# The join of two transformer blocks: extra TensorE multiplies around the last inner rows, one ScalarE table for squares and roots, tiles handled one by one

**Profile.** The page is one execution under the profiler, slowest core; times in us unless marked ns, Lnnn a source line. Parts: engine busy times, 40 slices in busy tenths (PEclk is TensorE's granted clock), DMA queues, the critical chain, the costliest instruction groups (busy, mean ns, idle before and its releaser), DMA issues.

```text
span 1702.7 us, 19449 instructions
## 1 busy us (share of the span) xinstructions
PE 1616.8 (95%) x7479; PEld 1306.7 (77%) x7479; DVE 1346.1 (79%) x1041; ACT 1197.6 (70%) x932; POOL 240.3 (14%) x170
## 2 busy tenths in 40 slices
PE   6999987999999999999999999999998999999998
PEld 5877865877877877877877877877866877778886
DVE  4476698899999999999999999999997235765343
ACT  4354356888888888888898898898875356663232
POOL 1402038131120120120120120121020000000000
PEclk9999988999999999999999999999999999999999
DMA  8412277999999999999999999999993312113211
GB/s 290 133 50 74 87 290 290 388 408 412 414 410 414 411 411 413 410 412 407 408 414 407 408 415 407 402 417 397 406 350 117 124 50 70 55 56 124 93 69 50
DMA packets 96191, 483.66 MB, mean 284 GB/s; under 512 B 14517, under 2 KB 16237, under 8 KB 46944
## 3 DMA queue, kind: packets, MB, share of 16 engines
q1 hardware_dynamic: 81696, 459.50, 67.3%
q0 software_dynamic: 10480, 18.17, 4.2%
q10 hardware_dynamic: 3920, 4.72, 0.8%
HBM read 475.91 MB, written 22.99 MB: 293 GB/s over the span
## 4 chain that ended last, share of the span: by engine, by line
PE 75%; DVE 12%; ACT 7%; issue 4%; DMA 1%; SPq 0%; DVEq 0%; ACTq 0%; POOLq 0%
PE PS L557 66%; ACT WH L1073 5%; DVE low L1426 4%; PE PS L799 3%; DVE WL L1426 3%; PE PS L1008 1%; DVE eu L1772 1%; DVE eu L1777 1%; PE PS L1020 1%; PE PS L813 1%; DVE hl L1763 1%; DMA xg<-h2d,tok 1%; PE PS L589 1%; PE PS L669 0%; PE PS L1001 0%
## 5 line engine op out<-in xcount | busy, mean ns | idle before, releaser
L1073 ACT ACTIVATE WH<-land 128x2048 fp32r<-128x2048 f32 x210 | 396.7, 1912 | 140.7 <-PE PS L557 140.0
L1073 ACT ACTIVATE WH<-ring 128x2048 fp32r<-128x2048 f32 x218 | 411.6, 1912 | 93.5 <-PE PS L557 86.3
L1426 DVE TENSOR_TENSOR low<-ring,WH 128x2048 fp32r<-128x2048 f32 x194 | 437.3, 2286 | 24.7 <-ACT WH L1073 23.7
L1426 DVE TENSOR_TENSOR WL<-land,WH 128x2048 fp32r<-128x2048 f32 x190 | 427.6, 2285 | 22.0 <-ACT WH L1073 21.3
L557 PE MATMUL PS<-WH,xh 128*128 128x512 f32 x512 | 162.7, 399 | 2.6 <-DVE low L1426 1.8
L2117 POOL DMA_INDIRECT accd<-ys,lists x28 | 59.9, 2138 | 742.5 <-ACT ys L1263 733.8
L557 PE MATMUL PS<-WH,hh 128*128 128x512 f32 x512 | 148.6, 392 | 0.0
L557 PE MATMUL PS<-WH,xs 128*128 128x512 f32 x512 | 144.0, 404 | 0.0
L557 PE MATMUL PS<-WH,xl 128*128 128x512 f32 x512 | 137.2, 390 | 0.0
L1426 DVE TENSOR_TENSOR WL<-ring,WH 128x2048 fp32r<-128x2048 f32 x24 | 54.8, 2289 | 81.7 <-ACT WH L1073 81.7
L557 PEld LDWEIGHTS PS<-WH,xs 128*128 128x128 f32 x512 | 98.2, 195 | 20.0
(11 more groups left out here) (434 smaller groups left out, 2957.2 us busy)
## 6 DMA issues: line engine op xcount, KB each, us to landing
land<-in_w_up_dram SPq DMA_DIRECT2D x71, 1024.0 KB, 9.2
ring<-in_w_down_dram SPq DMA_DIRECT2D x71, 1024.0 KB, 9.7
ring<-in_w_gate_dram SPq DMA_DIRECT2D x66, 1024.0 KB, 9.6
land<-in_w_gate_dram SPq DMA_DIRECT2D x62, 1024.0 KB, 10.2
ring<-in_w_up_dram SPq DMA_DIRECT2D x57, 1024.0 KB, 9.3
land<-in_w_down_dram SPq DMA_DIRECT2D x57, 1024.0 KB, 9.4
ring<-in_w_in_dram SPq DMA_DIRECT2D x19, 1024.0 KB, 12.1
land<-in_w_in_dram SPq DMA_DIRECT2D x13, 1024.0 KB, 5.4
```

Source lines behind the costliest of these rows:

```text
L1073: A.activation(WH[buf[n]], lands[spot[n]], ACT.Copy).then_inc(s_hi, 1)
L1426: V.tensor_tensor(WLn[n], lands[spot[n]], WH[buf[n]].bitcast(F32), SUB).then_inc(s_lo, 1)
```

**Starting point.**

| | us |
|---|---|
| median of 3 runs (1703.56 to 1708.95) | 1703.58 |
| profiled execution | 1704.04 |
| its span in the trace | 1702.7 |
| TensorE busy in the span (7479 multiplies) | 1616.8 |
| VectorE busy | 1346.1 |
| ScalarE busy | 1197.6 |
| GpSimd busy | 240.3 |

**Computes.**

```python
    y_buf = lax.map(expert_block, (x_buf, block_expert)).reshape(P, D)
    y_buf = y_buf * gate_buf[:, None].astype(y_buf.dtype)
    out = jax.ops.segment_sum(y_buf, tok_buf, num_segments=T + 1)[:T]
...
        x = x + moe_ffn(h, ...)
    return rmsnorm(x, normf_g)
...
        h = rmsnorm_2(x, norm_g)
        proj = jnp.einsum('bsd,de->bse', h, w_in[l])
        q, k, v, z_a, u_b, v_b, z_b, g_a, g_b = jnp.split(proj, pts, axis=-1)
```

**Patch.** Four edits.

1. **Inner rows.** `tensor_hold(bank, times)` is new: `times` multiplies of 512 columns over all 128 rows, of a weight part that has been there for long, into a bank that is rewritten afterwards; nothing reads their result. Three go ahead of the last expert's turns, seven behind. The bias product of tile 1 leaves this place: its first half goes to the start of `tensor_join`, its second between the `yh` and the `yl` products of tile 0.
2. **Table.** The root over one number that makes ScalarE load the root's table moves from the end of the experts, ahead of the branch, to the start of `scalar_join` behind it.
3. **Tiles one by one.** `combined` is cut in two (`gained` is the gain and the epsilon), `squares` too (`root3` is the second square and the root). Both engines now go tile by tile, each tile's addition and first square ahead of the tile before's end. On TensorE one unit of the projection stands between a tile's products and the next tile's turn: turn 0, v(0) first unit, turn 1, v(0) second unit, v(1) first unit, turn 2, and so on.
4. **Split.** Piece `second` + 2 is split behind all four tiles.

```diff
             if e == E:
                 tensor_down_bias(0)
+                tensor_hold(6, 3)
                 tensor_turn_mid(E - 1)
-                tensor_down_bias(1)
+                tensor_hold(2, 7)
...
-    def tensor_down_bias(j):
+    def tensor_down_bias(j, halves=(0, 1)):
...
-        for hf in range(2):
+        for hf in halves:
             mm(PS[:, 2 * j + hf, :], GtT[:, j], bd[:, 512 * hf:512 * hf + 512], True, True)
+
+    def tensor_hold(bank, times):
+        P.wait_ge(s_lo, n_d[E - 1, 0] + 1)
+        P.wait_ge(s_tl, t_rows[E - 1] + 1)
+        for _ in range(times):
+            mm(PS[:, bank, :], foldw, WH[buf[n_d[E - 1, 0]]][:, 0], True, True)
...
-    def tensor_v2(c):
-        mul = by_token(h3, l3)
+    def tensor_v2(c, kh):
         P.wait_ge(s_tall_lo, 8 + 2 * c + 2)
-        for kh in range(2):
-            unit(n_v2 + kh, kh, c, 2, mul)
+        unit(n_v2 + kh, kh, c, 2, by_token(h3, l3))

     def tensor_join():
+        tensor_down_bias(1, (0,))
         P.wait_ge(s_last, 3)
         P.wait_ge(s_ys, E)
         tensor_last(0, yh, False)
-        tensor_last(1, yh, False)
+        tensor_down_bias(1, (1,))
         P.wait_ge(s_last, 4)
         tensor_last(0, yl, True)
+        tensor_last(1, yh, False)
         tensor_last(1, yl, True)
         for j in (2, 3):
             tensor_down_bias(j)
             tensor_last(j, yh, False)
             tensor_last(j, yl, True)
         tensor_turn3(0)
-        tensor_turn3(1)
-        tensor_v2(0)
-        tensor_turn3(2)
-        tensor_v2(1)
-        tensor_turn3(3)
-        tensor_v2(2)
-        tensor_v2(3)
+        for c in range(4):
+            tensor_v2(c, 0)
+            if c < 3:
+                tensor_turn3(c + 1)
+            tensor_v2(c, 1)
...
-        A.activation(st[:, 28:29], C[:, EPS5:EPS5 + 1], ACT.Sqrt)
         high(second + 1)
         scalar_out(E - 1)

     def scalar_join():
+        A.activation(st[:, 28:29], C[:, EPS5:EPS5 + 1], ACT.Sqrt)
...
         squares(0)
-        squares(1)
-        keep_turned(0, 16, h3, join_banks)
-        keep_turned(1, 18, h3, join_banks)
+        root3(0)
+        for j in range(1, 4):
+            squares(j)
+            keep_turned(j - 1, 14 + 2 * j, h3, join_banks)
+            root3(j)
+        keep_turned(3, 22, h3, join_banks)
+        A.activation(st[:, 24:28], st[:, 8:12], ACT.Sqrt, scale=1.0 / D, bias=C[:, EPS5:EPS5 + 1]).then_inc(s_root, 1)
         high(second + NS - 1)
-        squares(2)
-        keep_turned(2, 20, h3, join_banks)
-        squares(3)
-        A.activation(st[:, 24:28], st[:, 8:12], ACT.Sqrt, scale=1.0 / D, bias=C[:, EPS5:EPS5 + 1]).then_inc(s_root, 1)
-        keep_turned(3, 22, h3, join_banks)
...
         combined(0)
-        combined(1)
-        twice_normed(0)
-        twice_normed(1)
-        low_turned(0, 16, h3, l3, join_banks)
-        combined(2)
-        low_turned(1, 18, h3, l3, join_banks)
-        low(second + NS - 1)
-        twice_normed(2)
-        combined(3)
-        low_turned(2, 20, h3, l3, join_banks)
+        gained(0)
+        for j in range(1, 4):
+            combined(j)
+            twice_normed(j - 1)
+            gained(j)
+            low_turned(j - 1, 14 + 2 * j, h3, l3, join_banks)
         twice_normed(3)
         low_turned(3, 22, h3, l3, join_banks)
+        low(second + NS - 1)
```

More of the change, by code:

```diff
@@ L1302, in squares, with root3 @@
             A.activation(JK3, X[:, j], ACT.Square, accum_out=st[:, 8 + j:9 + j]).then_inc(s_sq, 1)
+        def root3(j):
             A.wait_ge(s_gain, j + 1)
@@ L1832, in combined @@
         def combined(j):
-            i = j % 2
             V.wait_ge(s_bm, j + 1)
@@ L1836, in combined, with gained @@
             V.tensor_tensor(X[:, j], PS[:, 2 * j:2 * j + 2, :].rearrange("p b f -> p (b f)"), X[:, j], ADD).then_inc(s_cr, 1)
+        def gained(j):
+            i = j % 2
             V.wait_ge(s_cr, j + 1)
```

**Forecast.** Transfers and VectorE bound it up to the last expert; from 1267.6 to 1326.4 us one chain of work does. 4.3 us won by the first turn, 8.2 by the second projection: 1704.04 - 8.2 = 1695.8 us, range 1693.5 to 1699.5.

**Outcome.** Faster: a run takes 0.51% less time than it did.

| | before | changed |
|---|---|---|
| median of 8 runs each | 1703.57 (1703.02 to 1708.95) | 1695.47 (1693.51 to 1698.98) |
| profiled execution | 1704.04 | 1695.58 |
| its span | 1702.7 | 1694.3 |

The ratio is 0.9949, with a 95% interval from 0.9936 to 0.9962; the medians lie 8.1 us apart. The changed kernel is faster by 0.5%. For the profiled execution 1695.8 was forecast, for the median 1695.4.

What follows compares the result with a forecast made beforehand.

Steps and rivals of the forecast that it cites:

- Inner rows: Last expert's inner rows: start 0.8 us sooner, clock holds, 7.45 us instead of 10.1; together 3.45 us won.
- chain to the first turn ends: Tile 0 from addition through root to reciprocal and handing over: done at 1289.8 us, without the 1.28 us table load.
- slack of the moved split: Weight split of piece `second` + 2 behind all tiles: ready at 1315.5, wanted at 1318.2, 2.7 us spare, no cost.
- The half bias product: Second half of tile 1's bias product, between `yh` and `yl` of tile 0: 0.96 us long, costing 0.3 us.
- Queue against chain: First turn in the join: TensorE's queue, at 1291.1 us, ends 1.3 later than tile 0's chain and decides.
- The projection: Projection after the first turn: from 1293.7 us, eight units 22.0 and three turns 2.5, ending at 1318.2.
- (a): Rival: the clock falls at the inner rows all the same, 2.5 us back, 1698.3 us; chance 0.13.
- (b): Rival: the clock falls once in the join or behind the first turn, 1.7 us lost, 1697.5 us; chance 0.15.
- (c): Rival: late turns in the projection; one 2.71 us wait gives 1698.5 us, three eat all the gain; chance 0.08.
- (d): Rival: the clock stays at 1.2 GHz through the projection's 96 multiplies, 20 us lost, 1716 us; chance 0.03.
- The late fall: Clock fall at 1385.3 us, behind the join: may vanish, 1.7 us more, or stay; kept for the range, not counted.
- The sum: Whole execution: 1704.04 us less a gain of 8.2 gives 1695.8; chance 0.60.

Runs made afterwards that it cites:

- the long pair of experiments: Changed kernel with twenty float32 multiplies behind the turns replacing the ten, over 32 rows, then over 128: 1718.65 and 1702.59 us, one time each.
- the other 32-row kernel: Changed kernel with the ten full multiplies replaced by 32-row products, one ahead of the turns and two behind: 1698.86 us against 1703.96, 0.9973.

**Why the prediction was right, point by point.**

The changed kernel's times are given here less the 0.94 us by which this execution came later.

| step | forecast | measured |
|---|---|---|
| inner rows start | 1273.15 | 1273.17 |
| inner rows end | 1280.6 | 1280.7 |
| `yl` starts | 1281.86 | 1281.92 |
| X of tile 0 is added | 1284.3 | 1284.54 |
| chain to the first turn ends | 1289.8 | 1290.05 |
| first turn | 1291.1 | 1291.28 |
| first multiply of the projection | 1293.7 | 1293.89 |
| q projection | 1318.2 | 1318.54 |
| slack of the moved split | 2.7 | 3.0 |

- **Inner rows.** The starts and the pace came out, and the clock held. Without the ten multiplies it fell, so they are the cause here. The reason given for it, that the multiplies are full ones over 128 rows, is only half borne out: it fits the long pair of experiments, but in the other 32-row kernel, where products over 32 rows took the same idle time, the clock held twice, for 0.25 us more.
- **The half bias product.** This term was mis-sized. `yl` was to be taken up 1.53 us after the first `yh` product, and it took 1284.65 - 1282.97 = 1.68: the half product 1.04 and not 0.96, the `yh` pair in front of it 0.64 and not 0.57. So it cost 0.46 and not 0.3. With 0.06 by which the first `yh` product came later than forecast this is the 0.2 that runs through to the first turn, over half of the total error of 0.34; the rest is the projection's 0.15. The prediction halved the price of a whole bias product. But the rows show 1.04 us for two 32-row multiplies, 1.91 for four and, in the 32-row kernel, 1269.41 - 1266.64 = 2.77 for six: 0.43 each and some 0.17 once in a row, so that two halves apart cost more than a whole.
- **Queue against chain.** The forecast margin was 1.3 us, the measured one 1.23, and putting the table load back cost 0.1. Before, the chain was the limit with its 1.52 us wait; it isn't any more. The prediction put the shorter chain down to the missing load and to the order. The first isn't needed for it: with the load back, the order alone leaves no wait.
- **The projection.** Forecast 24.5 us from its first multiply, measured 1319.48 - 1294.83 = 24.65, with no idle time at any of the three turns. Tile 1 was the tightest, as said: ready 0.42 us ahead of its turn.
- **The rivals.** (a), the clock falling all the same, is what happens without the ten multiplies (2.5 us, the price named) but not with them. (b), one fall in the join: not in the changed kernel, where the 1.57 us wait and four times eight turns ran at 1.00. The Trainium skill's page "TensorE: Matmul & The Clock Gate", Part 4, says that work in transpose mode doesn't count as TensorE being busy in the same way. These turns at 1.00 don't bear that out; but in the kernel with the inner rows alone the clock did fall at the same kind of place, at 16 turns behind 1.05 us of waiting. No run tells why there and not here, so (b) deserved its chance. (c), late turns, came only when the unit ahead of turn 1 was taken away: 4.1 us, half of the gain in the stretch. (d), the clock low for all of the projection, was seen nowhere.
- **The late fall.** Left as a chance worth 1.7 us: it was gone in the changed kernel's first profiled execution and there in the second, worth 1.5 to 1.6.
- **The sum.** A stretch 7.88 us shorter against 8.2 forecast. That the profiled time came within 0.2 us (1695.58 against 1695.8) is partly luck: the 0.3 us that was forecast too much and the 0.94 of a later start are nearly taken back by the 1.5 of the missing fall.

**What to carry to other kernels.**

Where a chain and a queue race for the same start, work out both: it tells which edits pay (the order on TensorE, 4.1 us) and which don't once the others are in (the table load, 0.1), and what can still be moved (1.0 more, found by reading the margin). A short stretch of idle time and narrow products on TensorE can also cost the clock of the dense work behind it. Multiplies of data already there, put into time that was idle, kept it here: 2.5 us for ten. Six over 32 rows kept it too, in two executions; after idle time twenty over 32 rows did not, and twenty over 128 did, in one execution each. Compare a local stretch between two landmarks when the gain is not much larger than the wandering of whole executions.

**What was not expected of the hardware.**

- In one execution twenty 32-row float32 multiplies took 17.01 us without an idle gap, and for all but the first 0.5 us of them the granted clock was 0.50. They took 0.847 us each; at the upper level such a multiply took 0.478 in a row of four (1286.25 to 1288.16 in the changed kernel). The view shows TensorE fully busy there, 19.80 us of 19.80: a busy share of 100% says nothing about the clock.
- The same count over 128 rows took 8.18 us at 1.00, 0.409 us a multiply. By the 0.43 and 0.17 us above, twenty over 32 rows would take 8.8 at this level, as an estimate: four times the rows, and by this no longer.
- The same work at the same place may see a fall or not: the late fall was absent in the changed kernel's first profiled execution and present in its second, and 16 turns behind a wait ran at 1.00 before and at 0.57 with the inner rows changed. The latter kernel then went through 2.99 us of idle time and eight turns at 1.00, where the kernel before fell behind 2.71 us.
- The clock stayed at 1.00 in the changed kernel through 1.57 us of waiting right behind eight turns, while it fell after 0.69 us of idle time ahead of eight turns between 32-row products.
